# A two-layer transformer with a recurrent second block on one core: the gates' logarithm through sigmoid, and a head in 25 steps instead of 27

## The chip, the core and the metric

One core of a Trainium2 chip runs the whole program: TensorE (PE, matrix products into eight PSUM banks), VectorE (DVE), ScalarE (ACT, activation functions out of loadable tables), GpSimd (POOL) and SyncE (SP, which here only issues DMAs). Each engine runs its own list of instructions in order and waits on counting semaphores for the others. The metric is the device time of one execution in microseconds (us), as the median of several.

## What is computed

Tokens: 512, width 2048, float32. A first block has two attention layers. A second block projects to 16 units: 8 of an RWKV-7 kind ("rw") and 8 heads of an HGRN2 kind ("hg"), then an output projection and a layer norm. The change touches the hg heads alone:

```python
q, f_raw, i_in, z = jnp.split(hg, 4, axis=-1)
q = jax.nn.silu(q)
log_lb = jnp.log(jnp.maximum(lb, LB_FLOOR))
log_f = jnp.logaddexp(log_lb, jnp.log1p(-lb) + jax.nn.log_sigmoid(f_raw))
k = (1.0 - lb) * jax.nn.sigmoid(-f_raw)
o = _hgrn2_chunkwise(_heads(q), _heads(log_f), _heads(k), _heads(i_in))
o = o * lax.rsqrt(jnp.mean(o * o, -1, keepdims=True) + RMS_EPS_2)
return o.reshape(...) * g_norm_w * jax.nn.silu(z)
```

Both `log_sigmoid` and `logaddexp` need ln(1+exp(-|x|)), once for x = f_raw and once for x = the difference of the two arguments.

## The kernel before

**Products.** All weights stream in as slots of 128x1024 float32. ACT copies each slot into a rounded high part (L571) and DVE subtracts it for the low part (L739); TensorE then does three products for each tile: high by high, low by high, high by low (L280 to L282, or L284 to L286 where the activations are the other operand). A block is 16 steps of the contraction by 4 banks, so 64 tile steps of three 128x512 products, and eight slots. The text calls a tile step a point: block points run from 0 to 63. The blocks of the second half are, in order, rw0, wa, rw1, hg0, rw2, hg1, rw3, ..., hg5, rw7, hg6, hg7, out0 to out3. At a block's end DVE takes the four banks out (L1614 for rw, L1757 for hg, L1851 for out); the next block's first product into a bank waits for that (`bank_free`).

**Side work.** The arithmetic of an rw unit or an hg head is cut into small steps, and each step has a point. TensorE does a step's small products right after the tile step of its point. ACT and DVE run the steps in the same order, in half slots: those of points 8s to 8s+3, then the weight split of the slot s+2, then those of points 8s+4 to 8s+7. An hg head starts at point 1 of the block after its own and has 27 steps, m = 0 to 26, placed by

```python
def hg_at(h, m):
    rate = {UNITS - 2: 23, UNITS - 1: 20}.get(h, 45)
    return 64 * (BLOCK_OF["hg", h] + 1 - LANE0) + 1 + m * rate // 10
RW_K, HG_M = END + 6, 27
```

So heads 0 to 5 have a step each 4.5 points, head 6 one each 2.3, and head 7 one each 2.0. At one point the rw steps come ahead of the hg steps.

**A head.** m = 0: TensorE turns the input i, ACT does two sigmoids and copies the turned input out of its bank. m = 1: third sigmoid on ACT; DVE makes silu(q), |f| and the scaled k. m = 2: ACT's exp and ln (L1512, L1513). m = 3: four DVE operations (L1790 to L1793) to the next |x|. m = 4: exp and ln again. m = 5: sum and scan over time. m = 6 to 15: seven levels of a tree over time, and the diagonal: DVE makes differences (L1768, L1769), ACT their exp (L1548), DVE the mixes (L1775, L1776), TensorE the products (L1365, m = 8 to 15), DVE a masked copy of the result (L1224, `keep_where`). m = 16, 17: decayed k, turned (L1231) and copied (L1525). m = 18 to 21: four chunks of state (L1374, L1375, L1377; DVE's state update L1824; ACT's copy and sum of squares L1532, L1533). m = 22 to 26: norm, turn, gate, split and store.

**One shared bank.** The small products of both lanes, rw steps 0, 1, 2, 8 to 11 and 39 and the hg steps named, use bank 7 in turn (`D_BANK`): a product waits until the last user's readers are done. Of the rw steps, 8, 10 and 11 are turns (L1231) with an ACT copy behind (L1462), 9 is L1250 with DVE's L1693 behind, 2 is L1245 and 39 is L1259. The rw unit's first chunk products are L1276, each with two masked copies on DVE.

## Time and profile before

| | |
|---|---|
| median of 3 runs | 3149.29 us (3147.8 to 3150.74) |
| the profiled execution, its own time | 3149.93 us |
| its span | 3147.4 us |
| mean granted TensorE clock | 0.989 of full |
| second half, rw0 on | from about 1900 us of the span |

The profile gives each engine's busy time, each instruction's start and length, what an instruction's idle time ended with, and the clock granted to TensorE. Times inside the span are from its start. The ends of matmuls are modelled, and the start-to-start distance of two is the better measure of the pace.

### The profile page before, as it was taken

The numbers are of one execution on the slowest core, as the hardware profiler recorded it, in microseconds if no ns is written. First come the engines' busy times: TensorE is split into PE (matmuls) and PEld (weight loads), VectorE is DVE, ScalarE is ACT, GpSimd is POOL, SyncE is SP. The second block draws the span as 40 slices with busy tenths as digits, with TensorE's granted clock in tenths as the row PEclk, the third lists the DMA queues.
The fourth block names the chain that finished last, engine by engine and source line by source line (L and its number), as shares of the span: only waits on it lengthen the run. The fifth ranks groups of instructions, "written<-read, shape, count | busy, mean of one in ns | idle before, by whom it ended". The sixth has DMA issues, their size and how long they took to land.

```text
span 3147.4 us, 39360 instructions
## 1 busy us (share of the span) xinstructions
PE 3027.5 (96%) x15418; PEld 2426.4 (77%) x15418; DVE 1697.6 (54%) x2880; ACT 1214.8 (39%) x2131; POOL 283.5 (9%) x517
## 2 busy tenths in 40 slices
PE   9999999999989999999999989999999998989897
PEld 7778787878778877777778868787787877868786
DVE  6454545454533336556553364656666665565547
ACT  5343434343432324334333333434444343434422
POOL 0110101010100000000000002202022020203001
PEclk9999999999999999999999999999999999999899
DMA  4222222222234322222134322212222131224334
GB/s 163 74 81 81 81 81 81 81 81 81 81 108 147 104 84 68 74 67 65 63 118 142 116 82 79 89 54 89 74 69 89 61 96 54 89 68 142 134 128 154
DMA packets 86007, 288.99 MB, mean 92 GB/s; under 512 B 12080, under 2 KB 12720, under 8 KB 85568
## 3 DMA queue, kind: packets, MB, share of 16 engines
q1 hardware_dynamic: 69696, 243.66, 23.7%
q0 software_dynamic: 16128, 42.81, 4.4%
q8 instruction: 124, 2.03, 0.3%
q14 instruction: 59, 0.48, 0.1%
HBM read 261.13 MB, written 25.17 MB: 91 GB/s over the span
## 4 chain that ended last, share of the span: by engine, by line
PE 83%; DVE 9%; ACT 4%; issue 2%; DMA 1%; POOL 1%; DVEq 0%; ACTq 0%; SPq 0%; POOLq 0%
PE bank L280 15%; PE bank L282 14%; PE bank L281 14%; PE bank L284 7%; PE bank L286 7%; PE bank L285 7%; PE bank L1365 2%; PE bank L1296 1%; PE bank L1301 1%; ACT mc_split L571 1%; PE bank L337 1%; DVE mc_split L739 1%; PE bank L317 1%; PE bank L472 1%; PE bank L485 1%
## 5 line engine op out<-in xcount | busy, mean ns | idle before, releaser
L739 DVE TENSOR_TENSOR mc_split<-mc,mc_split 128x1024 fp32r<-128x1024 f32 x434 | 534.9, 1233 | 817.1 <-ACT mc_split L571 816.1
L280 PE MATMUL bank<-ma_split,mc_split 128*128 128x512 f32 x2304 | 957.3, 415 | 12.3 <-DVE ma_split L893 7.6
L282 PE MATMUL bank<-ma_split,mc_split 128*128 128x512 f32 x2304 | 905.9, 393 | 0.0
L281 PE MATMUL bank<-ma_split,mc_split 128*128 128x512 f32 x2304 | 902.2, 392 | 0.0
L571 ACT ACTIVATE mc_split<-mc 128x1024 fp32r<-128x1024 f32 x434 | 457.8, 1056 | 687.6 <-PE bank L284 364.3
L280 PEld LDWEIGHTS bank<-ma_split,mc_split 128*128 128x128 f32 x2304 | 436.5, 189 | 121.0 <-issue 48.7
L282 PEld LDWEIGHTS bank<-ma_split,mc_split 128*128 128x128 f32 x2304 | 434.8, 189 | 97.3
L281 PEld LDWEIGHTS bank<-ma_split,mc_split 128*128 128x128 f32 x2304 | 437.3, 190 | 78.9 <-issue 4.3
L284 PE MATMUL bank<-mc_split,ma_split 128*128 128x512 f32 x576 | 231.1, 401 | 5.0 <-DVE mb L1757 3.4
L286 PE MATMUL bank<-mc_split,ma_split 128*128 128x512 f32 x576 | 225.6, 392 | 0.0
L285 PE MATMUL bank<-mc_split,ma_split 128*128 128x512 f32 x576 | 225.2, 391 | 0.0
L284 PE MATMUL bank<-mc_split,mb_split 128*128 128x512 f32 x512 | 203.6, 398 | 1.0 <-DVE mc L976 1.0
L286 PE MATMUL bank<-mc_split,mb_split 128*128 128x512 f32 x512 | 201.1, 393 | 0.0
L285 PE MATMUL bank<-mc_split,mb_split 128*128 128x512 f32 x512 | 201.0, 393 | 0.0
L580 ACT ACTIVATE mc<-bank,stat 128x128 f32<-128x128 f32 (+3 forms) x128 | 67.6, 528 | 280.3 <-DVE stat L747 279.9
L284 PEld LDWEIGHTS bank<-mc_split,ma_split 128*128 128x128 f32 x576 | 109.1, 189 | 27.2 <-issue 6.6
L286 PEld LDWEIGHTS bank<-mc_split,ma_split 128*128 128x128 f32 x576 | 108.7, 189 | 23.6
L285 PEld LDWEIGHTS bank<-mc_split,ma_split 128*128 128x128 f32 x576 | 109.2, 190 | 20.7
L615 ACT ACTIVATE mc<-bank,stat 128x256 f32<-128x256 f32 (+1 forms) x128 | 55.8, 443 | 153.7 <-DVE stat L839 153.7
L284 PEld LDWEIGHTS bank<-mc_split,mb_split 128*128 128x128 f32 x512 | 97.3, 190 | 21.4 <-issue 1.9
L286 PEld LDWEIGHTS bank<-mc_split,mb_split 128*128 128x128 f32 x512 | 97.1, 190 | 20.7
L285 PEld LDWEIGHTS bank<-mc_split,mb_split 128*128 128x128 f32 x512 | 97.2, 190 | 19.5
(366 smaller groups left out, 3729.7 us busy)
## 6 DMA issues: line engine op xcount, KB each, us to landing
mc<-in_w SPq DMA_DIRECT2D x434, 512.0 KB, 3.5
x<-mc POOLq DMA_DIRECT2D x8, 1024.0 KB, 5.2
y<-mb_split SPq DMA_DIRECT2D x28, 256.0 KB, 2.7
ma_split<-y POOLq DMA_DIRECT2D x28, 256.0 KB, 4.3
mb<-in_xt SPq DMA_DIRECT2D x8, 512.0 KB, 9.9
mc<-in_x POOLq DMA_DIRECT2D x4, 1024.0 KB, 5.6
mc<-x POOLq DMA_DIRECT2D x4, 1024.0 KB, 6.5
mats<-mc POOLq DMA_DIRECT2D x32, 128.0 KB, 2.2
```

What stands on the lines that cost most here:

```text
L280: mm = pe.matmul(banks[j][:], wh[:, c], act_hi[:, kt, :], start=(kt == 0), stop=False)
L281: pe.matmul(banks[j][:], wl[:, c], act_hi[:, kt, :], start=False, stop=False)
L282: last = pe.matmul(banks[j][:], wh[:, c], act_lo[:, kt, :], start=False, stop=(kt == KT - 1))
L284: mm = pe.matmul(banks[j][:], act_hi[:, kt, c], wh, start=(kt == 0), stop=False)
L285: pe.matmul(banks[j][:], act_hi[:, kt, c], wl, start=False, stop=False)
L286: last = pe.matmul(banks[j][:], act_lo[:, kt, c], wh, start=False, stop=(kt == KT - 1))
L317: mm = pe.transpose(T_BANK[:, kb * P:(kb + 1) * P], prob[:, n % 2, kb * P:(kb + 1) * P], ident[:])
L571: act.activation(w_high[:, s % NH, :, :], w_raw[:, s % NR, :, :], ACT.Copy).then_inc(w_hi, 1)
L580: act.activation(prob[:, n % 2, 0:nk], S_BANK[n % 2][:, 0:nk], ACT.Exp, bias=nmax[:, k:k + 1], accum_out=rsum[:, k:k + 1]).then_inc(p_exp, 1)
L615: ins = act.activation(sprob[:, n % 2, e, 0:nk], S_BANK[e][:, 2 * P * (n % 2):2 * P * (n % 2) + nk], ACT.Exp, bias=nmax2[:, i + e:i + e + ...
L739: dve.tensor_tensor(w_low[:, s % NR, :, :], w_raw[:, s % NR, :, :], w_high[:, s % NH, :, :].bitcast(F32), ALU.subtract).then_inc(w_lo, 1)
L1365: mm = pe.matmul(to[:, c], lhs[:, c * P:(c + 1) * P], frm[:, c], start=True, stop=True)
```

## The change

ln(1+exp(-|x|)) was ln(1+e) with e = exp(-|x|), an exp and a ln. It becomes -ln(sigmoid(|x|)): a sigmoid and a ln, with the sign taken up by the DVE operations that follow. The gates' three sigmoids now stand between the two logarithms, as step m = 1, and go into the mix buffers. The absolute value of f is DVE's first step, m = 0, ahead of everything of the head. The logarithms are at m = 0 and m = 2 on ACT, the scan is at m = 3, and each later step has a number lower by two: the level products are m = 6 to 13, the turn of k m = 15, the chunks m = 16 to 19, the end m = 20 to 24. The distance of two steps becomes 4.8 points for heads 0 to 5, 2.4 for head 6, 2.1 for head 7.

```diff
-                rate = {UNITS - 2: 23, UNITS - 1: 20}.get(h, 45)
+                rate = {UNITS - 2: 24, UNITS - 1: 21}.get(h, 48)
                 return 64 * (BLOCK_OF["hg", h] + 1 - LANE0) + 1 + m * rate // 10
-            RW_K, HG_M = END + 6, 27
+            RW_K, HG_M = END + 6, 25
...
             def hg_act(act, st, h, m):
+                if m in (0, 2):
+                    act.wait_ge(h_lf, 2 * h + m // 2 + 1)
+                    st(act.activation(hl, hl, ACT.Sigmoid))
+                    act.activation(hl, hl, ACT.Ln).then_inc(h_ln, 1)
                 if m == 0:
-                    act.wait_ge(h_in, 4 * h + 4)
-                    act.activation(he, hqs, ACT.Sigmoid).then_inc(h_sig, 1)
-                    act.activation(hk, hf, ACT.Sigmoid, scale=-1.0).then_inc(h_sig, 1)
                     d_wait(act, "hg", h, 0)
                     act.activation(hitm, D_BANK[:], ACT.Copy).then_inc(d_free, 1)
                 if m == 1:
-                    act.activation(hkd, hz, ACT.Sigmoid).then_inc(h_sig, 1)
-                if m in (2, 4):
-                    act.wait_ge(h_lf, 2 * h + m // 2)
-                    st(act.activation(hl, hl, ACT.Exp, scale=-1.0))
-                    act.activation(hl, hl, ACT.Ln, bias=1.0).then_inc(h_ln, 1)
-                if m == 6:
+                    act.wait_ge(h_in, 4 * h + 4)
+                    if h:
+                        d_wait(act, "hg", h - 1, 13)
+                    act.activation(mix[0], hqs, ACT.Sigmoid).then_inc(h_sig, 1)
+                    act.activation(hk, hf, ACT.Sigmoid, scale=-1.0).then_inc(h_sig, 1)
+                    act.activation(mix[1], hz, ACT.Sigmoid).then_inc(h_sig, 1)
+                if m == 4:
                     level_exp(act, h, 0)
...
             def hg_dve(dve, st, h, m):
+                if m == 0:
+                    for j in range(4):
+                        dve.wait_ge(bank_free[j], freed(BLOCK_OF["hg", h] + 1, j))
+                    dve.scalar_tensor_tensor(hl, hf, -1.0, hf, ALU.mult, ALU.max).then_inc(h_lf, 1)
                 if m == 1:
-                    dve.wait_ge(h_sig, 3 * h + 2)
-                    st(dve.tensor_tensor(hqs, hqs, he, ALU.mult))
-                    dve.scalar_tensor_tensor(hl, hf, -1.0, hf, ALU.mult, ALU.max).then_inc(h_lf, 1)
-                    st(dve.tensor_scalar(hk, hk, lb[OML], None, ALU.mult))
+                    dve.wait_ge(h_ln, 2 * h + 1)
+                    st(dve.scalar_tensor_tensor(hb, hf, 0.0, hl, ALU.min, ALU.add))
+                    st(dve.tensor_scalar(hl, hb, lb[L1M], lb[LLB], ALU.add, ALU.subtract))
+                    st(dve.tensor_scalar(hb, hb, lb[L1M], lb[LLB], ALU.add, ALU.max))
+                    dve.scalar_tensor_tensor(hl, hl, -1.0, hl, ALU.mult, ALU.max).then_inc(h_lf, 1)
                 if m == 2:
                     dve.wait_ge(h_sig, 3 * h + 3)
-                    st(dve.scalar_tensor_tensor(hz, hz, hpar[:, h, 1:2], hkd, ALU.mult, ALU.mult))
+                    st(dve.tensor_tensor(hqs, hqs, mix[0], ALU.mult))
+                    st(dve.tensor_scalar(hk, hk, lb[OML], None, ALU.mult))
+                    st(dve.scalar_tensor_tensor(hz, hz, hpar[:, h, 1:2], mix[1], ALU.mult, ALU.mult))
                 if m == 3:
-                    dve.wait_ge(h_ln, 2 * h + 1)
...
-                if m == 5:
                     dve.wait_ge(h_ln, 2 * h + 2)
-                    st(dve.tensor_tensor(hf, hf, hl, ALU.add))
-                    st(dve.tensor_tensor_scan(hb, reset, hf, 0.0, ALU.mult, ALU.add))
+                    st(dve.tensor_tensor(hl, hb, hl, ALU.subtract))
+                    st(dve.tensor_tensor_scan(hb, reset, hl, 0.0, ALU.mult, ALU.add))
```

**Place 1, the end of block rw3 on VectorE (head 1; the same at the end of rw2 to rw7).** L739 is the last weight split, L1611 (before) and L1614 (after) the memset ahead of the take of the four banks, L1224 a masked copy of a head's product. Before:

```order
L1224 COPY_PREDICATED mb<-lmaskt,bank 128x8x32
L739 TENSOR_TENSOR mc_split<-mc,mc_split 128x1024
L1611 MEMSET mb 128x4
L1614 TENSOR_TENSOR mb<-bank,mc 128x512 x4
L1617 TENSOR_TENSOR mb<-mb 128x2048
L1619 SCALAR_TENSOR_TENSOR mb<-mb,mc 128x512 x4
L1224 COPY_PREDICATED mb<-lmaskt,bank 128x4x64
```

Now:

```order
L1224 COPY_PREDICATED mb<-lmaskt,bank 128x4x64
L739 TENSOR_TENSOR mc_split<-mc,mc_split 128x1024
L1224 COPY_PREDICATED mb<-lmaskt,bank 128x512
L1614 MEMSET mb 128x4
L1617 TENSOR_TENSOR mb<-bank,mc 128x512 x4
L1620 TENSOR_TENSOR mb<-mb 128x2048
L1622 SCALAR_TENSOR_TENSOR mb<-mb,mc 128x512 x4
```

The head's last product (the diagonal, 128x512) had point 4 of the next block and now has point 63, so its masked copy moved from behind the take to right ahead of it.

**Place 2, the start of head 1 on ScalarE (block rw3).** L1507 (before) and L1509 (after) copy the turned input out of the shared bank; L571 is a weight split. Before:

```order
L1462 ACTIVATE mc<-bank 128x512
L1504 ACT_TABLE_LOAD
L1504 ACTIVATE mb<-mb 128x512
L1505 ACTIVATE mb<-mb 128x512
L1507 ACTIVATE mb<-bank 128x512
L571 ACTIVATE mc_split<-mc 128x1024
```

Now:

```order
L1462 ACTIVATE mc<-bank 128x512
L1505 ACT_TABLE_LOAD
L1505 ACTIVATE mb<-mb 128x512
L1506 ACT_TABLE_LOAD
L1506 ACTIVATE mb<-mb 128x512
L1509 ACTIVATE mb<-bank 128x512
L571 ACTIVATE mc_split<-mc 128x1024
```

A table load and the sigmoid and ln of |f| came ahead of the copy in place of two gate sigmoids. Over the whole program ScalarE has 134 table loads before and 126 now, one fewer for each head.

**Place 3, points 12 to 14 of block hg2 on TensorE (head 1's later steps).** L1242 is the rw step 1, L1245 the rw step 2. Before:

```order
L1242 MATMUL bank<-mc 128x512
L280 MATMUL bank<-ma_split,mc_split 128x512
L281 MATMUL bank<-ma_split,mc_split 128x512
L282 MATMUL bank<-ma_split,mc_split 128x512
L1231 MATMUL bank<-ident,mb 128x128 x3
L280 MATMUL bank<-ma_split,mc_split 128x512
L281 MATMUL bank<-ma_split,mc_split 128x512
L282 MATMUL bank<-ma_split,mc_split 128x512
L1245 MATMUL bank<-mb,small 128x512
```

Now:

```order
L1242 MATMUL bank<-mc 128x512
L280 MATMUL bank<-ma_split,mc_split 128x512
L281 MATMUL bank<-ma_split,mc_split 128x512
L282 MATMUL bank<-ma_split,mc_split 128x512
L1375 MATMUL bank<-mb 128x128
L1377 MATMUL bank<-mb 128x128
L280 MATMUL bank<-ma_split,mc_split 128x512
L281 MATMUL bank<-ma_split,mc_split 128x512
L282 MATMUL bank<-ma_split,mc_split 128x512
L1245 MATMUL bank<-mb,small 128x512
```

The turn of k moved up to point 9, and the first chunk of the state, whose results DVE and ACT both read, stands at point 13 in its place.

## Rows read from the trace of the kernel before

**Rows 1.** The page: busy time of each engine, share of the span, instructions.
```profile
PE 3027.5 (96%) x15418; PEld 2426.4 (77%) x15418; DVE 1697.6 (54%) x2880; ACT 1214.8 (39%) x2131; POOL 283.5 (9%) x517
```

**Rows 2.** TensorE's waits: line, releaser, us in total, times, longest.
```profile
PE bank L1365 <- DVE mb L1776: 14.0, 2, 7.4
```

**Rows 3.** Timeline, head 7's diagonal: start, us, engine, line, [idle before <-releaser].
```profile
2971.77 1.05 PE L1365 MATMUL bank<-mb 128*128 128x128 f32 x8
2972.97 0.74 DVE L1224 COPY_PREDICATED mb<-lmaskt,bank 128x512 f32<-128x512 uint8 x1 [1.89 <-PE bank L1365]
```

**Rows 4.** Timeline, ends of blocks rw6 (2611) and rw7 (2759).
```profile
2611.62 0.06 DVE L1611 MEMSET mb<- 128x4 f32 x1
2611.73 1.89 DVE L1614 TENSOR_TENSOR mb<-bank,mc 128x512 f32<-128x512 f32 x3
...
2612.57 0.47 PE L280 MATMUL bank<-ma_split,mc_split 128*128 128x512 f32 x1 [1.23 <-DVE mb L1614]
...
2759.37 0.47 PE L280 MATMUL bank<-ma_split,mc_split 128*128 128x512 f32 x1 [0.48 <-DVE mb L1614]
```

**Rows 5.** Timeline, start of head 1.
```profile
2127.17 0.69 DVE L1710 TENSOR_TENSOR mb<-mb 128x512 f32<-128x512 f32 x1
...
2128.05 0.58 ACT L1507 ACTIVATE mb<-bank 128x512 f32<-128x512 f32 x1
2128.68 1.12 PE L1250 MATMUL bank<-mb,small 128*128 128x512 f32 x2 [1.59 <-ACT mb L1507]
```

**Rows 6.** Timeline, start of head 2: chunk products and their masked copies.
```profile
2270.51 1.21 DVE L739 TENSOR_TENSOR mc_split<-mc,mc_split 128x1024 fp32r<-128x1024 f32 x1
2271.95 1.36 DVE L1224 COPY_PREDICATED mc<-tril,bank 128x512 f32<-128x512 uint8 x2 [0.24 <-PE bank L1276]
...
2276.58 1.13 PE L1276 MATMUL bank<-mc 64*128 64x256 f32 x8 [0.48 <-DVE mc L1224]
```

**Rows 7.** Timeline, points 12 to 14 of block hg2, and a release of bank 7.
```profile
2209.21 1.22 DVE L1655 TENSOR_TENSOR_SCAN mb<-mc,mb 128x512 f32<-128x512 f32 x1
...
2210.07 1.12 PE L1245 MATMUL bank<-mb,small 128*128 128x512 f32 x2
...
2795.36 0.34 DVE L1824 SCALAR_TENSOR_TENSOR mb<-mb,bank 128x128 f32<-128x128 f32 x1
2796.33 0.66 PE L1231 MATMUL bank<-ident,mb 128*128 128x128 f32 x4 [3.67 <-ACT mb L1533]
```

**Rows 8.** Timeline, TensorE's stalls at heads 0 and 4, and its pace behind one.
```profile
2049.62 1.85 PE L1365 MATMUL bank<-mb 128*128 128x128 f32 x8 [2.66 <-DVE mb L1224]
...
2052.12 0.63 PE L282 MATMUL bank<-ma_split,mc_split 128*128 128x512 f32 x1
2052.55 0.63 PE L280 MATMUL bank<-ma_split,mc_split 128*128 128x512 f32 x1
...
2655.07 0.49 PE L1374 MATMUL bank<-mb 128*128 128x128 f32 x2 [1.90 <-ACT mb L1533]
2659.36 1.11 PE L1231 MATMUL bank<-ident,mb 128*128 128x128 f32 x4 [2.87 <-ACT mb L1533]
```

**Rows 9.** Table by stretch: us, busy time by engine, granted TensorE clock, DMA share, GB/s.
```profile
2920.00:2931.00 11.00, 7.56 (x29) 6.41 (x28) 4.29 (x9) 3.09 (x5) 3.66 (x6) 0.69 0.69 232
```

**Rows 10.** Timeline, head 7's take and TensorE's stall on it.
```profile
2919.59 0.69 DVE L1845 TENSOR_TENSOR mb_split<-mb,mb_split 128x512 fp32r<-128x512 f32 x1
...
2923.01 2.48 DVE L1757 TENSOR_TENSOR mb<-bank,mc 128x512 f32<-128x512 f32 x4 [2.54 <-DMA y<-mb_split]
2923.85 0.76 PE L284 MATMUL bank<-mc_split,ma_split 128*128 128x512 f32 x1 [3.44 <-DVE mb L1757]
```

**Rows 11.** Timeline, head 6's first product, behind its chain.
```profile
2858.26 1.08 PE L1365 MATMUL bank<-mb 128*128 128x64 f32 x4 [6.55 <-DVE mb L1776]
```

**Rows 12.** ScalarE's table loads by line: count, busy us, mean ns.
```profile
L1512 ACT ACT_TABLE_LOAD x16 | 20.5, 1283 | 0.3
L1513 ACT ACT_TABLE_LOAD x16 | 20.5, 1283 | 0.3
```

More of the change, by code:

```diff
@@ L1164, in programs @@
             D_USES = {("rw", k): 1 for k in (0, 1, 2, *range(PART_B, CHUNKS), END + 3)}
-            D_USES |= {("hg", m): 1 for m in (0, *range(8, 16), 17, 24)} | {("hg", m): 1 + (m < 21) for m in range(18, 22)}
+            D_USES |= {("hg", m): 1 for m in (0, *range(6, 14), 15, 22)} | {("hg", m): 1 + (m < 19) for m in range(16, 20)}
             D_BEFORE, D_INDEX = {}, {}
@@ L1355, in hg_pe @@
                     turn4(pe, D_BANK, hi_).then_inc(d_done, 1)
-                if 8 <= m < 16:
-                    lv = m - 8
+                if 6 <= m < 14:
+                    lv = m - 6
                     if lv < LEVELS:
@@ L1366, in hg_pe @@
                     mm.then_inc(d_done, 1)
-                if m == 17:
+                if m == 15:
                     pe.wait_ge(h_kd, 2 * h + 2)
                     turn4(pe, D_BANK, hkd, NCH - 1).then_inc(d_done, 1)
-                if 18 <= m < 22:
-                    c = m - 18
+                if 16 <= m < 20:
+                    c = m - 16
                     pe.wait_ge(h_s, NCH * h + c + 1)
@@ L1379, in hg_pe @@
                     mm.then_inc(d_done, 1)
-                if m == 24:
+                if m == 22:
                     pe.wait_ge(h_ready, h + 1)
@@ L1520, in hg_act @@
                     level_exp(act, h, 1)
-                if 7 <= m < 12:
-                    level_exp(act, h, m - 5)
-                if m == 17:
-                    d_wait(act, "hg", h, 17)
+                if 5 <= m < 10:
+                    level_exp(act, h, m - 3)
+                if m == 15:
+                    d_wait(act, "hg", h, 15)
                     act.activation(hkdtm[:, 0:SEQ - CH], D_BANK[:, 0:SEQ - CH], ACT.Copy).then_inc(d_free, 1)
-                if 18 <= m < 22:
-                    c = m - 18
+                if 16 <= m < 20:
+                    c = m - 16
                     if c < NCH - 1:
@@ L1533, in hg_act @@
                     act.activation(hkd[:, 0:P], D_BANK[:, 0:P], ACT.Square, accum_out=hss[:, c:c + 1]).then_inc(d_free, 1)
-                if m == 22:
-                    d_out(act, "hg", h, 21)
+                if m == 20:
+                    d_out(act, "hg", h, 19)
                     act.activation(hroot, hss, ACT.Sqrt, bias=eps[HGRN_EPS], scale=1.0 / P).then_inc(h_root, 1)
-                if m == 25:
+                if m == 23:
                     act.wait_ge(y_h, h + 1)
@@ L1803, in hg_dve @@
                     dve.memset(hs_, 0.0).then_inc(h_s, 1)
-                if m == 6:
+                if m == 4:
                     level_in(dve, 1, h)
-                if 7 <= m < 14:
-                    level_mix(dve, m - 7, h)
-                if 7 <= m < 12:
-                    level_in(dve, m - 5, h)
-                if 8 <= m < 16:
+                if 5 <= m < 12:
+                    level_mix(dve, m - 5, h)
+                if 5 <= m < 10:
+                    level_in(dve, m - 3, h)
+                if 6 <= m < 14:
                     d_wait(dve, "hg", h, m)
-                    lv, to, frm = m - 8, att, four(D_BANK[:])
+                    lv, to, frm = m - 6, att, four(D_BANK[:])
                     if lv < LEVELS:
@@ L1815, in hg_dve @@
                     keep_where(dve, to, level_mask(lv), frm).then_inc(d_free, 1)
-                if m == 16:
+                if m == 14:
                     dve.wait_ge(h_exp, 3 * h + 3)
@@ L1819, in hg_dve @@
                     dve.tensor_tensor(hkd, hkd, hk, ALU.mult).then_inc(h_kd, 1)
-                if 18 <= m < 21:
-                    c = m - 18
+                if 16 <= m < 19:
+                    c = m - 16
                     d_wait(dve, "hg", h, m)
@@ L1827, in hg_dve @@
                     dve.sem_inc(d_free, 1)
-                if m == 23:
+                if m == 21:
                     dve.wait_ge(h_root, h + 1)
@@ L1833, in hg_dve @@
                     dve.tensor_tensor(h3, h3, hrstd.unsqueeze(2).broadcast_to([P, NCH, P]), ALU.mult).then_inc(h_ready, 1)
-                if m == 24:
-                    d_wait(dve, "hg", h, 24)
+                if m == 22:
+                    d_wait(dve, "hg", h, 22)
                     dve.tensor_tensor(hz, D_BANK[:], hz, ALU.mult).then_inc(y_h, 1)
@@ L1838, in hg_dve @@
                     dve.sem_inc(d_free, 1)
-                if m == 26:
+                if m == 24:
                     dve.wait_ge(y_h_hi, h + 1)
```

4 lines of the change are left out of this document (removed).

## The prediction

> **What bounds the kernel now.** I read the page first: TensorE is busy for 96% of the span, VectorE for 54%, ScalarE for 39% [rows 1]. So work taken from ScalarE or VectorE is worth nothing by itself, and a TensorE stall added or removed is worth its length. Next came TensorE's waits, and then the timeline around each start and end of a head. The stalls that heads cause are few: two before the first level product of heads 6 and 7, 14.0 us together, the longer one 7.4 [rows 2]; the wait for head 7's take, 3.44 [rows 10]; waits for bank 7 at heads 0, 4 and 5 of 2.66, 1.90, 2.87 and 3.67 [rows 7, 8]. Behind a long stall the clock is lower: after the 2.66 two high products start 0.43 apart [rows 8], which is the 1.2 GHz level, and the 11 us around the 3.44 stall had a mean granted clock of 0.69 [rows 9]. At the 2.4 GHz level I take about 0.23 for a product, a little over half of 0.43, and so 0.69 for a point of three. By the tail of products still slow I count 1.7 us lost behind the 2.66 stall and 3.1 behind the 3.44 one.
>
> **Method.** The profiled execution took 3149.93, 2.5 more than its span and 0.6 more than the median. Every term below is added to 3149.93; plus is slower.
>
> **What is removed.** One exp, one load and some ScalarE time go from each head. A load takes 1283 ns and the exp and the ln of a pair have one each, 16 and 16 for eight heads [rows 12]; now the second pair shares its sigmoid table with the gates. In heads 0 to 5 the log chain ends well ahead of its products, so nothing comes of it there: TensorE doesn't wait on it. Only heads 6 and 7 could gain.
>
> The Trainium skill ("ScalarE: Activation LUTs", sections "Table sets: the hidden batching unit" and "Rules for kernel authors") says that exp and ln can share one table set and need one load, not two. By it the old pair would be the cheap one, and sigmoid with ln, in two sets, the dear one: a load more for each pair, not one fewer for each head. The trace disagrees, with 16 loads at each of the two lines, and I keep the rows.
>
> **A. Ends of blocks rw2 to rw7 (place 1): +10.3.** The diagonal of heads 0 to 5 now stands at point 63, and its masked copy right ahead of the take of the banks. Head 7 shows such a diagonal in full: product at X = 2971.77, copy at X+1.20, 0.74 long [rows 3]. The memset then starts near X+1.9 and the take 0.11 later, at X+2.0; the next block's first product follows a take by 0.84 (2611.73 to 2612.57) [rows 4], at X+2.83. Without the diagonal in the way TensorE would go on at X+0.8. That is 2.0 us at each of six ends, 12.0; the idle there now goes, 1.23 and 0.48 at the two ends that have any [rows 4]. 12.0 - 1.7 = 10.3. Ends: if DVE's copy of the diagonal fell behind the take nothing would be added, but order fixes it ahead, so I bound it by 1.2 to 2.8 per end, 7 to 15.
>
> **B. Start of head 1 (place 2): +4.7.** TensorE's L1250 waits for the copy out of bank 7, which ended at 2128.63 and let it start at 2128.68 after 1.59 idle [rows 5]. Now the copy stands behind |f| (0.69 on DVE, free at 2127.86 behind L1710 [rows 5]), a sigmoid, a table load and a ln. 2127.86 + 0.69 + 0.6 + 1.28 + 0.6 + 0.6 = 2131.6: 3.1 later. Behind it the second step's load and three sigmoids delay the rw lane's copies of bank 7 by 0.7, and the lane's masked chunk copies come 0.9 later. In the other heads the first product of the head is far from an rw step, and the copy has room. Between 2 and 6.
>
> **C. Start of head 2: +2.2.** Here the rw chunks run beside the head: the masked copies (1.36 for two) follow a split of 1.21, and TensorE already waits 0.48 on them [rows 6]. |f| puts 0.69 ahead, ScalarE's first step is longer, and m = 1 has four DVE operations (2.7) where three (2.0) stood. I take +1.5 and +0.7. Between 0 and 4.
>
> **D. Point 13 (place 3): +4.8.** The rw step 2 (L1245) now follows the first state chunk in bank 7, and that chunk's DVE reader stands behind the rw scan. For head 1 the scan ends at 2210.43, and a release through the reader takes 0.97 more (its start to TensorE's [rows 7]): 2211.40, where L1245 now starts at 2210.07: 1.33. The same working gives 0.35 to 1.35 for the six heads, 4.8 together. Below, 0 if DVE gets to the reader before the scan; above, 8.
>
> **E, F. Small ones: +2.0.** Head 3's turn stands directly behind the rw step 9 in bank 7: one release, 0.97 [rows 7], so +1.0. At heads 4 and 5 L1343 waits for a pushed-back DVE copy, +0.5 each, an estimate.
>
> **G. Clock: +3.5.** Head 1's idle of 1.59 + 3.1 = 4.7 in one piece is longer than the 2.66 that lost 1.7 by the clock, and two more places may join. Twice 1.75; between 0 and 15, if each of the six new ends cost it too.
>
> **H. The last two heads: -0.9.** Head 6: ScalarE and DVE reach the first level product at the same time as before, near 2858.3 [rows 11]; the log chain would be 2 us shorter, but the weight split of point 4 now falls into it, 1.2 on DVE [rows 6] and about as much on ScalarE. TensorE however arrives four points (19 to 15) or 2.7 us earlier, so its idle of 6.55 [rows 11] grows to 9.3: +2.7, and +0.8 for the clock. Head 7's take: its wait is for a DMA out of a buffer that L1845 fills at 2919.59, 3.4 ahead of the take [rows 10]. L1845 now stands ahead of the last split, near 2915.9, so DMA is done at the block's end: -2.5 of idle, and -3.1 by the clock. Head 7's own chain from its take is 5.5 us shorter (one load of 1.28, two gate sigmoids and three DVE operations out of it, and a split passed), TensorE again arrives 2.7 earlier, and the 3.1 of slow pace that had covered chain are gone: -5.5 + 2.7 + 3.1 = +0.3. A masked copy of level 1 behind a split gives +0.9. Sum 2.7 + 0.8 - 5.6 + 0.3 + 0.9 = -0.9. Between -7 and +6.
>
> **I. Stalls that go: -7.5.** Head 0's 2.66 [rows 8] and the 1.7 behind it are replaced by a wait near 1.6 for the bank at point 9: -2.8. Head 4's 1.90 and 2.87 [rows 8] and their clock go since the chunks no longer meet the rw lane's steps there, while about 2.6 comes back at the rw step 9: -4.7. Head 5's 3.67 [rows 7] stays. Between -11 and -2.
>
> **Sum.** 10.3 + 4.7 + 2.2 + 4.8 + 2.0 + 3.5 - 0.9 - 7.5 = +19.1, so 3149.93 + 19.1 = **3169**.
>
> **Rivals.**
> - *Faster.* The boundary costs nothing: the masked copy gets in during the tail of the products, because their ends are modelled and the four banks are in truth read only after the last product. What is left of the change is then I and head 7's take, -2.8 - 4.7 - 5.6 = -13, 3137. For it speaks that the rw blocks' ends now have DVE idle; against it the order, which puts a copy behind the product and ahead of the take at six ends. It needs A below 1 us per end and B to D mostly hidden. 7%.
> - *No change.* A comes at the low end (1.2 per end, 5.5 in all), D at 2, C at 0, G at 0, and the gains as worked out: 5.5 + 4.7 + 2 + 2 - 8.4 = +5.8, and down to 0 with B at its low end. 3150 to 3156. 13%.
> - *More of the clock.* The new idles at the block ends bring the 1.2 GHz level each time: six times 1.7 more, 10, gives 3179, and with the high ends of B and D 3186. For: each end already follows a dense stretch, and 2.66 was enough at head 0. Against: the existing 1.23 and 0.48 ends left no slow tail. 20%.
> - *The page's rule* of shared sets: two loads more per head, in the chains of heads 6 and 7 alone, up to four times 1.28 or +5 on top, 3174. The rows at L1512 and L1513 leave it 1%.
> - *It doesn't do what it says*: the order has 126 loads against 134, so a load per head does go. No chance of its own.
>
> **How the numbers follow.** Forecast near 3169: 59%; more of the clock: 20% and the rule 1%, both slower; no change 13%; faster 7%. 0.2% is 6.3 us, about what a measurement can tell. Slower 0.80, same 0.13, faster 0.07. The range of eight in ten leaves out the faster case and the lower part of no change at one end, and the top of the clock case at the other: 3154 to 3186.
>
> **What would show it right or wrong.** A: at the ends of rw2 to rw7 TensorE's first product waits near 2 us on the take, right behind a diagonal of 128x512. B: L1250 idle 4.7 behind the copy at head 1. D: L1245 idle 0.3 to 1.35 at point 14. H: waits on the mixes of 9.3 and near 7.6 at heads 6 and 7 in place of 6.55 and 7.4, and no 3.44 at head 7's take. I: no 2.66 at head 0, no 1.90 and 2.87 at head 4. 126 table loads. Wrong if the block ends show no idle behind the diagonal; if idle at heads 6 and 7 shrinks, since then the shorter log chain is worth what I gave away; or if TensorE's busy time grows by more than 5 us, which would be the clock case.

## The result, and the profile after

The changed kernel takes 3167.85 us, the median of 5 runs (3167.45 to 3169.27); before took 3150.39 (3147.8 to 3151.48) in the same number. The ratio is 1.0057, with a 95% interval of 1.0045 to 1.007: slower by 17.5 us, where 19 was forecast. The profiled execution took 3169.27 and spans 3167.5. Of all the timed executions below, one of the kernel with the diagonal and the first chunk moved took 5011.4 us at a mean granted clock of 0.554, and it is left out of that kernel's median and ratio.

The page of the changed kernel, busy time by engine:

```profile
PE 3027.3 (96%) x15418; PEld 2424.8 (77%) x15418; DVE 1697.9 (54%) x2880; ACT 1204.2 (38%) x2123; POOL 281.8 (9%) x517
```

Beside [rows 1]: ScalarE lost 10.6 us and eight instructions, the table loads. TensorE's busy time is the same to 0.2. The span grew by 20.1 with no work added, so idle time is what to look for. Up to the take of rw0, where the two programs are the same, this profile is 2.6 ahead of before's (the take starts at 1902.12 against 1904.70), so the second half alone grew by 22.6. Summing all rows of the view of TensorE's waits gives 102.7 us for before and 123.2 for after, 20.5 more. That leaves some 2 to 3 us of the second half that no wait of the view shows; it stays open. The largest rows of after, and those of the places that the prediction spoke of (line, releaser, us in total, times, longest):

```profile
PE bank L1365 <- DVE mb L1779: 15.4, 4, 9.4
PE bank L280 <- DVE mb L1617: 10.6, 6, 1.8
...
PE bank L1343 <- DVE mc L1752: 7.3, 4, 2.9
PE bank L1245 <- ACT mb L1536: 5.3, 6, 1.3
...
PE bank L1250 <- ACT mb L1509: 4.5, 1, 4.5
...
PE bank L1365 <- DVE mb L1224: 4.2, 4, 1.6
```

Two of these rows name their places. The take of an rw block holds TensorE six times for 1.77 (10.6), where before had two waits of together 1.7 ([rows 4]); the six waits at the rw step 2 (5.3) are new. The first row answers to [rows 2].

**An rw block's end.** Timeline of after, end of rw6; it answers to [rows 4]:

```profile
2628.84 1.11 PE L1365 MATMUL bank<-mb 128*128 128x128 f32 x8
2629.04 0.29 DVE L1744 COPY mc<-bank 128x128 f32<-128x128 f32 x1 [1.94 <-PE bank L1311]
2630.10 0.72 DVE L1224 COPY_PREDICATED mb<-lmaskt,bank 128x512 f32<-128x512 uint8 x1 [0.77 <-PE bank L1365]
2630.77 0.06 DVE L1614 MEMSET mb<- 128x4 f32 x1
2630.88 1.89 DVE L1617 TENSOR_TENSOR mb<-bank,mc 128x512 f32<-128x512 f32 x3
2631.72 0.47 PE L280 MATMUL bank<-ma_split,mc_split 128*128 128x512 f32 x1 [1.77 <-DVE mb L1617]
```

From the diagonal to the masked copy 1.26, to the take 2.04, to the next product 2.88: the forecast had 1.20, 2.0 and 2.83.

**The rw step 2.** Timeline of after, point 13 and 14 of block hg6:

```profile
2800.14 1.23 DVE L1658 TENSOR_TENSOR_SCAN mb<-mc,mb 128x512 f32<-128x512 f32 x1
...
2801.61 0.34 DVE L1828 SCALAR_TENSOR_TENSOR mb<-mb,bank 128x128 f32<-128x128 f32 x1
2801.98 0.28 ACT L1535 ACTIVATE mb<-bank 128x128 f32<-128x128 f32 x1 [1.96 <-DVE mb L1828]
2802.16 0.27 ACT L1536 ACTIVATE mb<-bank 128x128 f32<-128x128 f32 x1
```

The chunk's reader stands behind the rw scan on VectorE, ScalarE's two behind that, and the next user of bank 7 behind them: TensorE's L1245 starts at 2802.57, 0.96 after the reader, where [rows 7] had 0.97.

**The start of head 1.** Timeline of after; it answers to [rows 5]:

```profile
2125.41 0.68 DVE L1786 SCALAR_TENSOR_TENSOR mb<-mb 128x512 f32<-128x512 f32 x1
2126.13 0.63 ACT L1505 ACTIVATE mb<-mb 128x512 f32<-128x512 f32 x1 [1.52 <-DVE mb L1786]
2126.77 1.28 ACT L1506 ACT_TABLE_LOAD   x1
2128.07 0.63 ACT L1506 ACTIVATE mb<-mb 128x512 f32<-128x512 f32 x1
2128.60 0.58 ACT L1509 ACTIVATE mb<-bank 128x512 f32<-128x512 f32 x1
2129.23 2.07 PE L1250 MATMUL bank<-mb,small 128*128 128x512 f32 x2 [4.52 <-ACT mb L1509]
```

The chain is |f|, sigmoid, load, ln, copy, product, and TensorE idles 4.52 where it had idled 1.59. The load costs 1.30 from its start to the next ACTIVATE's. The Trainium skill ("ScalarE: Activation LUTs", section "What ACT_TABLE_LOAD costs") gives 1.283 for the load and about 1.38 for a drain with it, 2.66 for a switch; the load agrees, the drain isn't seen here.

The granted clock follows the idle. The table by stretch (last four columns: idle left out, granted clock, DMA share, GB/s), first after, then before, same 7 us:

```profile
2128.00:2135.00 7.00, 4.90 (x16) 3.15 (x16) 3.55 (x6) 2.89 (x5) 0.00 (x0) 0.76 0.01 2
```

```profile
2128.00:2135.00 7.00, 5.45 (x26) 4.08 (x27) 4.90 (x7) 4.08 (x8) 0.00 (x0) 1.00 0.01 2
```

0.76 is a mix of the 1.2 and the 2.4 GHz level behind the 4.52 idle; 1.00 is the upper level throughout.

**The last two heads.** Timeline of after; they answer to [rows 10, 11] and the 7.4 of [rows 2]:

```profile
2877.55 1.73 PE L1365 MATMUL bank<-mb 128*128 128x64 f32 x7 [9.36 <-DVE mb L1779]
...
2938.80 0.69 DVE L1849 TENSOR_TENSOR mb_split<-mb,mb_split 128x512 fp32r<-128x512 f32 x1
...
2942.93 2.47 DVE L1760 TENSOR_TENSOR mb<-bank,mc 128x512 f32<-128x512 f32 x4
...
2943.76 0.47 PE L284 MATMUL bank<-mc_split,ma_split 128*128 128x512 f32 x1 [0.32 <-DVE mb L1760]
...
2956.27 0.49 PE L1322 MATMUL bank<-mc 128*128 128x128 f32 x2 [2.55 <-DVE mc L1744]
...
2964.93 1.40 PE L1365 MATMUL bank<-mb 128*128 128x64 f32 x8 [3.85 <-DVE mb L1779]
...
2970.60 1.11 PE L1365 MATMUL bank<-mb 128*128 128x64 f32 x8 [1.61 <-DVE mb L1224]
```

Head 6: 9.36 in place of 6.55. The take of head 7 finds its DMA landed, 4.1 after the subtraction, and TensorE idles 0.32 in place of 3.44. Head 7's block gives it back: 2.55, 3.85, 1.61 in place of one wait of 7.43. The 2.55 is a product of the rw lane (L1322), the other two are the head's.

### The profile page after: what moved, and what is told of

It reads as the page before. It is cut to its first block, busy times and chain, and to the rows that moved or that the text cites. A ratio compares the mean times of both kernels' runs of the same rounds, so it can differ in the third digit from the quotient of the medians.

```text
span 3167.5 us, 39368 instructions
## 1 busy us (share of the span) xinstructions
PE 3027.3 (96%) x15418; PEld 2424.8 (77%) x15418; DVE 1697.9 (54%) x2880; ACT 1204.2 (38%) x2123; POOL 281.8 (9%) x517
## 4 chain that ended last, share of the span: by engine, by line
PE 83%; DVE 10%; ACT 4%; issue 2%; POOL 0%; DMA 0%; DVEq 0%; ACTq 0%
PE bank L280 15%; PE bank L282 14%; PE bank L281 14%; PE bank L284 7%; PE bank L286 7%; PE bank L285 7%; PE bank L1365 2%; PE bank L1296 1%; PE bank L1301 1%; DVE mc_split L739 1%; PE bank L337 1%; ACT mc_split L571 1%; PE bank L317 1%; PE bank L472 1%; PE bank L485 1%
## 5 line engine op out<-in xcount | busy, mean ns | idle before, releaser
L280 PE MATMUL bank<-ma_split,mc_split 128*128 128x512 f32 x2304 | 956.9, 415 | 21.3 <-DVE mb L1617 10.6
L739 DVE TENSOR_TENSOR mc_split<-mc,mc_split 128x1024 fp32r<-128x1024 f32 x434 | 535.3, 1234 | 811.4 <-ACT mc_split L571 809.8
L571 ACT ACTIVATE mc_split<-mc 128x1024 fp32r<-128x1024 f32 x434 | 457.6, 1056 | 708.9 <-PE bank L284 364.4
```

The costliest lines, as they stand in the source:

```text
L280: mm = pe.matmul(banks[j][:], wh[:, c], act_hi[:, kt, :], start=(kt == 0), stop=False)
L571: act.activation(w_high[:, s % NH, :, :], w_raw[:, s % NR, :, :], ACT.Copy).then_inc(w_hi, 1)
L739: dve.tensor_tensor(w_low[:, s % NR, :, :], w_raw[:, s % NR, :, :], w_high[:, s % NH, :, :].bitcast(F32), ALU.subtract).then_inc(w_lo, 1)
```

## The experiments

The kernels were timed in four groups, each with the kernel before on the same chip; the changed kernel's 3167.85 comes from its own comparison above. Before's median moved between 3148.38 and 3150.7 from group to group, so a difference across groups is given in the medians and also against each group's own before. Timed runs of one kernel spread over 3 to 10 us (before's in one group over 17), with mean granted clocks from 0.985 to 0.993. Beside the medians two sums over the profiled execution are given. The wait sum is the sum of all rows of the view of TensorE's waits (before 102.7, after 123.2). The slow time is how long TensorE was busy at the lower level of its clock in the second half (1900 to 3100 us of the span): 32.5 in before, 31.5 in after. A product starts each 0.43 at that level and each 0.23 at the upper one, so slow time costs near half its length.

### The new arithmetic at the old places

```diff
-                rate = {UNITS - 2: 24, UNITS - 1: 21}.get(h, 48)
+                rate = {UNITS - 2: 23, UNITS - 1: 20}.get(h, 45)
+                m += 2 * (m > 2)
                 return 64 * (BLOCK_OF["hg", h] + 1 - LANE0) + 1 + m * rate // 10
```

> The new arithmetic with the old places: rates 45, 23, 20, and every step from m = 3 on at the point that m + 2 had. Theory (the 20 us lie in the places): the 1.77 idles at the six block ends and the 5.3 at L1245 go; left are the start of head 1 (L1250 idle near 4.5 in place of 1.6) and of head 2 (+1), and at heads 6 and 7 a chain that is 2 to 4 us shorter: 3147 to 3155, about 3151. Rival (the 20 us lie in the new sequence inside a head, its copy behind two logarithm steps and its heavier steps): at least 3160.

Measured: 3156.88 (3152.04 to 3160.49, 10 runs), before 3148.38, ratio 1.0023 (1.0013 to 1.0032). Wait sum 105.6. The 1.77s and the waits at L1245 are gone, head 1 waits 4.51, 0.87, 0.50 and 1.65, head 6's wait is 4.60: the waits are as expected, the time is 2 us above the range. Two things of the trace bear on it. One is a wait on a DMA of the rw lane through the chip's memory, on which TensorE waited 0.97 in the profile of before:

```profile
2585.12 1.97 PE L1292 MATMUL bank<-ident,mc 128*128 128x128 f32 x8 [5.47 <-DMA mc<-inv]
```

The other is the clock: the slow time is 52.7, where before has 32.5, and costs some 10 us. One of the added slow stretches, the row of this kernel first and before's second, each right behind the same wait of TensorE (1.89 and 1.90 at the product whose line in before is L1343; columns as above):

```profile
2372.00:2379.00 7.00, 7.00 (x34) 6.28 (x35) 1.84 (x3) 1.98 (x7) 0.00 (x0) 0.76 0.01 1
```

```profile
2368.00:2375.00 7.00, 6.72 (x44) 6.09 (x45) 2.00 (x4) 2.30 (x8) 0.00 (x0) 1.00 0.06 10
```

The same wait was followed by the lower level once and not the other time. With 2.7 of waits the 10 account for the 12.3 us by which this profile's second half is longer. Its run was one of the slowest (3159.59; the quickest took 3152.04), but the clock is in the median too: the median run has 0.988 where before's has 0.990, which over 3150 us is worth some 6 us, an estimate. So with the places most of the extra waits go (20.5 us become 2.9), but in the medians only half of the time (17.5 become 8.5), and most of what is left is clock. Why this kernel meets the lower level more often isn't shown.

### The old arithmetic at the new places

```diff
-                rate = {UNITS - 2: 23, UNITS - 1: 20}.get(h, 45)
-                return 64 * (BLOCK_OF["hg", h] + 1 - LANE0) + 1 + m * rate // 10
+                rate = {UNITS - 2: 24, UNITS - 1: 21}.get(h, 48)
+                return 64 * (BLOCK_OF["hg", h] + 1 - LANE0) + 1 + ((m - 2) * rate // 10 if m > 4 else 3 * m * rate // 50)
```

> The old arithmetic with the new places: each step from m = 5 on stands at the point where the changed kernel has m - 2, and m = 0 to 4 are spread over the points ahead. Theory (places): near 2.0 idle at each of the six block ends, 5.3 at L1245, the idle ahead of head 6's first product 9 or more, L1250 at head 1 back near 1.6: 3162 to 3175, about 3167. Rival (sequence inside a head): 3150 to 3154.

Measured: 3169.11 (3166.33 to 3176.53, 4 runs), ratio 1.0068 (1.0052 to 1.0084). Wait sum 121.8. Its waits on the take and at the rw step 2:

```profile
PE bank L280 <- DVE mb L1614: 10.6, 6, 1.8
PE bank L1245 <- ACT mb L1533: 5.3, 6, 1.3
```

The same two rows as in the changed kernel, with none of its arithmetic: the places alone make a slowdown as large. The edit also sets the old head's first five steps closer together than in either kernel, which bears on head 1: L1250 is back at 1.59, though a masked copy of the lane now holds TensorE for 4.04, so that head 1 waits 6.5 in all; head 6's wait is 11.45, longer than with the new arithmetic by 2.1, which is what the shorter logarithm chain is worth there.

### The diagonal one point later

```diff
-                return 64 * (BLOCK_OF["hg", h] + 1 - LANE0) + 1 + m * rate // 10
+                return 64 * (BLOCK_OF["hg", h] + 1 - LANE0) + 1 + m * rate // 10 + (h < 6 and m == 13)
```

> The changed kernel, the diagonal (m = 13) of heads 0 to 5 one point later, so at point 0 of the next block and its masked copy behind the take. Theory (the copy ahead of the take holds TensorE): the six idles of 1.77 go, 10.6 us, less what stood there before (1.2 and 0.5): 3167.9 - 9.5 = about 3158. Rival (TensorE would wait for the take there anyway, or the wait moves to the product of point 0, as the bank's last reader is as late): under 3 us, 3165 or more.

Measured: 3157.76 (3152.66 to 3160.82, 6 runs), ratio 1.0031 (1.0019 to 1.0044), 10.1 below the changed kernel's median where 9.5 was expected, or 8.1 if each is taken against the before of its own comparison. Wait sum 113.2, 10.0 less. Of six waits on the take two are left, those that before had:

```profile
PE bank L280 <- DVE mb L1617: 1.7, 2, 1.2
```

One small product moved by one point is about half of the slowdown.

### The copy out of bank 7 first

```diff
             def hg_act(act, st, h, m):
+                if m == 0 and h < 6:
+                    d_wait(act, "hg", h, 0)
+                    act.activation(hitm, D_BANK[:], ACT.Copy).then_inc(d_free, 1)
                 if m in (0, 2):
...
-                if m == 0:
+                if m == 0 and h >= 6:
```

> The changed kernel, the copy out of bank 7 at m = 0 (L1509) of heads 0 to 5 ahead of the sigmoid and ln of |f| on ScalarE. Theory (L1250 at head 1 waits for that copy): its idle of 4.5 falls to 1.6 or less, and the lane's later waits shrink by about 1: 3167.9 - 3.5 = about 3164. Rival (the lane is late anyway and only the name of the releaser changes): within 1 us of 3168.

Measured: 3173.5 (3168.51 to 3175.73, 4 runs), ratio 1.0076 (1.0061 to 1.0091). Wait sum 123.0. Not faster, and outside both expectations. The wait at L1250 is gone, and the next step of the lane waits instead, as its ScalarE part stands behind the load, the ln and a weight split:

```profile
2127.24 1.04 ACT L571 ACTIVATE mc_split<-mc 128x1024 fp32r<-128x1024 f32 x1
2128.18 0.76 ACT L1473 ACTIVATE mb<-bank,mc 128x512 f32<-128x512 f32 x1
...
2129.00 0.55 PE L1231 MATMUL bank<-ident,mb 128*128 128x128 f32 x3 [2.71 <-ACT mb L1473]
```

At head 1 the waits fall from 7.5 to 4.9. The rest is lost again in pieces: a new 0.94 at head 0, 0.8 at the level products of heads 3 to 5 (2.13, 1.94 and 1.31 where after had 2.82, 1.81 and none), 0.7 at heads 6 and 7. That the median is 5.6 above the changed kernel's isn't explained by these waits. The two ratios' intervals overlap, and the runs' clocks are lower, 0.988 to 0.990 against 0.990 and 0.991, which by the estimate above is worth about as much.

### The first state chunk behind the rw step 2 as well

```diff
-                return ... + (h < 6 and m == 13)
+                return ... + (h < 6 and m == 13) + 2 * (h < 6 and m == 16)
```

> On top of the diagonal one point later (median 3157.8, TensorE's idle at L1245 0.92, 1.09, 0.46, 0.52, 1.00, 1.28, together 5.3): the first state chunk (m = 16) of heads 0 to 5 two points later, from point 13 to 15, behind the rw step 2. Theory (term D, the chunk's readers hold bank 7): those six idles go and nothing takes their place, 5.3 us: near 3152.5. Rival (the chunk now waits for rw step 2's reader in the same bank, so the idle only changes its line): within 2 us of 3157.8.

Measured: 3149.13 (3147.23 to 3150.42, nine runs; 3149.43 with the tenth, of 5011.4), before 3150.7, ratio 0.9998 (0.9988 to 1.0007): level with before. Wait sum 105.9, 7.3 less than the one above. The row of L1245 is gone from the waits, and nothing new stands at L1375. The step is 8.6 in the medians (10.2 if each is taken against its own before) where 5.3 was expected; 2.1 of the rest is a wait of head 7 that was 3.16 there and is 1.06 here, which the edit, of heads 0 to 5, doesn't touch.

### Heads 6 and 7 at the old places

```diff
-                rate = {UNITS - 2: 24, UNITS - 1: 21}.get(h, 48)
+                rate = {UNITS - 2: 23, UNITS - 1: 20}.get(h, 48)
+                m += 2 * (m > 2 and h >= 6)
```

> The changed kernel, heads 6 and 7 alone with the places of before from m = 3 on (rates 23 and 20). Theory (TensorE's earlier arrival cancels the shorter chain): idle ahead of head 6's first product 9.4 falls to 4.6, the one at head 7's take rises from 0.3 to 3.4, the later ones of head 7 fall from about 8.2 to 4.3; in all 18.1 of idle becomes 12.3: 3167.9 - 4 = about 3164. Rival (the whole 1.1 gain of log chain is lost whatever the places): within 2 us of 3168.

Measured: 3167.03 (3163.59 to 3173.03, 4 runs), ratio 1.006 (1.0045 to 1.0075). Wait sum 117.6, 5.6 less, and each wait is the expected one: 4.71 at head 6's first product, 3.45 at the take, 2.56, 1.46 and 0.24 later. The median shows 0.8 of it. Two things in the trace bear on the rest. The slow time is 36.5, 5.0 more than after's, and gives back 2.5: slow stretches stand behind the take (2944) and behind the rw lane's product in the same block (2958). And code that the kernels share ran slower: VectorE's first take of rw0 started at 1902.12 in the profile of after and at 1905.08 in this one. The second half is 3.8 shorter. By the trace the move gains, by four timed runs it can't be told.

### Heads 0 to 5 start later

```diff
-                rate = {UNITS - 2: 24, UNITS - 1: 21}.get(h, 48)
+                rate = {UNITS - 2: 23, UNITS - 1: 20}.get(h, 45)
+                m += 2 * (m > 2 or h < 6)
```

> The new arithmetic with every step m of heads 0 to 5 at the point that m + 2 had before, so that a head starts at point 10 and not 1; heads 6 and 7 with the old places from m = 3 on. Theory (what the new arithmetic costs is the start of heads 1 and 2 among the rw lane's steps, 7.5 us of idle at head 1 where before had 3.4; at the old places it was the only large cost left): head 1's idle falls to 3 or less and head 2's below 2, total 5 less than with the start at point 1, whose median was 3156.9 and whose lowest 3152.0: near 3149, 3144 to 3152, level with before or a little under it. Rival (the two ScalarE steps with their loads hold the lane wherever they stand): 3154 or more.

Measured: 3154.48 (3149.73 to 3158.68, 8 runs), ratio 1.001 (0.9996 to 1.0025). Wait sum 101.3, below before's 102.7. The time is where the rival had it, and the theory's step failed: at the start of head 1 the wait at L1250 is gone, but TensorE waits 0.87 and then 4.03 on the lane's masked copy, 4.9 where 3 or less was expected. The slow time is 52.8 against 32.5, some 10 us, which with 1.4 less of waits makes the 8.5 by which this profile's second half is longer. It is the slowest of the eight runs; the median run's clock is 0.9875 against 0.989, some 5 us by the estimate above, and so covers the 3.8 in the medians. Neither theory had the clock in it.

### Head 1 alone starts later

```diff
+                if h == 1 and m < 3:
+                    return 64 * (BLOCK_OF["hg", h] + 1 - LANE0) + 10 + 2 * m
```

> The changed kernel, with head 1's first three steps at points 10, 12 and 14 and not 1, 5 and 10, behind the rw steps 9, 10, 11 and 39 (points 2 to 6). Putting the copy ahead of the first logarithm only moved the wait to the next rw step (2.7 at L1231, total idle as before). Theory (it is the queue on ScalarE and DVE, whole steps of the head ahead of whole rw steps, that TensorE waits for): the 4.5, 0.9, 0.5 and 1.6 at head 1 shrink to 2 in all: -5, 3163. Rival (bank 7 alone, so that the rw steps find it late still): within 2 us of 3168.

Measured: 3168.94 (3168.52 to 3171.53, 4 runs), ratio 1.0067 (1.005 to 1.0083), within the rival's range. Wait sum 121.6, 1.6 less. The wait only moved, to the lane's masked copy, which stands behind a weight split of VectorE that waits for ScalarE's, which stands behind the head's logarithm:

```profile
2135.75 1.28 ACT L1508 ACT_TABLE_LOAD   x1
2137.04 0.63 ACT L1508 ACTIVATE mb<-mb 128x512 f32<-128x512 f32 x1
2137.58 0.58 ACT L1511 ACTIVATE mb<-bank 128x512 f32<-128x512 f32 x1
2138.05 1.04 ACT L571 ACTIVATE mc_split<-mc 128x1024 fp32r<-128x1024 f32 x1
...
2139.13 1.22 DVE L739 TENSOR_TENSOR mc_split<-mc,mc_split 128x1024 fp32r<-128x1024 f32 x1 [4.07 <-ACT mc_split L571]
2140.28 1.33 DVE L1226 COPY_PREDICATED mc<-tril,bank 128x512 f32<-128x512 uint8 x2
```

So it was neither bank 7 alone nor the order of two steps. Sigmoid, load and ln of |f| are one piece of ScalarE work that begins with a wait for VectorE, and what of the lane stands behind it is late. Head 1's waits are 7.5 in the changed kernel, 4.9 in either other order that was tried, 3.4 before, and 6.5 with the old exp, load and ln set closer. That the piece is the cause is read from these orders; no run takes it away.

### All three moves, and two more edits

The diagonal and the chunk as above, and heads 6 and 7 at the old places:

> The diagonal and the first chunk moved as before (median 3149.4), and heads 6 and 7 with the old places from m = 3 on. Theory (independent terms): the last-heads move took 5.8 us of TensorE idle (head 6's first product 9.4 to 4.7, head 7's take 0.3 to 3.4, head 7's products 8.2 to 4.3), so 3149.4 - 4 = about 3145.5, below before. Rival (its timed gain over the changed kernel was 0.8 in the medians, so the clock behind the 3.4 idle at the take gives it back): 3148 to 3151.

Measured: 3147.16 (3143.53 to 3151.63, 11 runs), before 3148.78, ratio 0.9996 (0.9987 to 1.0005). Wait sum 103.0. 2.0 below the kernel without the last move, or level with it if both are taken against the before of their groups: neither expectation was met. The theory's 4 was too much: head 7's waits in the kernel without the move were already down to 2.53, 2.26 and 1.06.

With head 1's first steps later as well:

> As the one with all three moves, and head 1's first three steps at points 10, 12 and 14. Theory (at head 1 idle only falls from 7.5 to 4.9, as the lane's masked copy waits 4.0 on the head's VectorE work instead): 1 to 3 below the one without it. Rival (the late start costs clock or later waits as much): the same within 1 us.

Measured: 3144.67 (3140.47 to 3148.26, 11 runs), ratio 0.9987 (0.9978 to 0.9996). 2.5 below, as the theory had it, though the intervals of the two ratios overlap; wait sum 101.5, 1.5 less. In the changed kernel the same edit showed nothing in four runs.

With head 6's last steps earlier in place of that:

```diff
+                if h == 6 and m > 19:
+                    return 64 * (BLOCK_OF["hg", h] + 1 - LANE0) + 1 + m * 24 // 10
```

> As the one with all three moves, and head 6's last steps (m = 20 to 24) at the places of the changed kernel, points 49 to 58, so that its last subtraction stands ahead of the last weight split of the block. Theory (head 7's take waits for the DMA behind that subtraction): the 3.4 idle at the take falls to 0.3 and the slow stretch behind it goes, 3 to 5 below the one without it, near 3141.5. Rival (head 7's products wait for the chain from its take; TensorE just arrives earlier): under 1 us.

Measured: 3141.61 (3138.85 to 3144.65, 11 runs), ratio 0.9977 (0.9968 to 0.9986). 5.5 below the one without it, and below both kernels. Wait sum 99.8, 3.2 less; the slow time is 23.1 against 26.8, and the stretch behind the take (2927) is gone. The take and TensorE behind it, first in the kernel without the edit, then with it:

```profile
2921.29 0.69 DVE L1850 TENSOR_TENSOR mb_split<-mb,mb_split 128x512 fp32r<-128x512 f32 x1
2924.71 1.89 DVE L1761 TENSOR_TENSOR mb<-bank,mc 128x512 f32<-128x512 f32 x3 [2.53 <-DMA y<-mb_split]
```

```profile
2915.03 0.68 DVE L1852 TENSOR_TENSOR mb_split<-mb,mb_split 128x512 fp32r<-128x512 f32 x1
2919.16 2.47 DVE L1763 TENSOR_TENSOR mb<-bank,mc 128x512 f32<-128x512 f32 x4
```

Measured from the block's last weight split (L739, at 2920.15 and then 2917.70), the subtraction moved from 1.14 behind its start to 2.67 ahead, 3.8 earlier, and TensorE's and VectorE's waits for its DMA are gone.

### Head 6's last steps earlier, in the kernel before

```diff
                 rate = {UNITS - 2: 23, UNITS - 1: 20}.get(h, 45)
+                if h == 6 and m > 21:
+                    return 64 * (BLOCK_OF["hg", h] + 1 - LANE0) + 1 + (m - 2) * 24 // 10
```

> The kernel before with its old arithmetic in 27 steps, only head 6's last five steps (m = 22 to 26) at points 49 to 58, so that its last subtraction stands ahead of the last weight split. Theory (the take's 3.4 wait and the slow pace behind it come from that place alone and have nothing to do with the logarithm): idle at the take 3.4 to 0.3, head 7's own wait of 7.4 grows by less than 2 since its chain starts with the take: -3 to -5 against before, near 3144.5; what the kernel with all moves has beyond that (3141.6) is what the new arithmetic and its places are worth. Rival (head 7's chain takes it all): within 1 us of before.

Measured: 3145.66 (3140.06 to 3149.1, 11 runs), before 3149.88, ratio 0.9988 (0.9979 to 0.9997): 4.2 below. TensorE's waits at the take and at head 7's first product:

```profile
2927.54 0.47 PE L284 MATMUL bank<-mc_split,ma_split 128*128 128x512 f32 x1 [0.32 <-DVE mb L1759]
...
2951.82 1.94 PE L1367 MATMUL bank<-mb 128*128 128x64 f32 x8 [7.43 <-DVE mb L1778]
```

0.32 for 3.44, and 7.43 as before: head 7's chain starts with its take, so it moved along. So the gain doesn't need the new logarithm. What is left for the new arithmetic with its mended places is 0.9977 against 0.9988; the intervals overlap, so it may be worth 3.5 us or nothing.

## Why the prediction was right, and where it was off

The forecast was +19.1, the span shows +20.1, its second half alone +22.6, and the medians +17.5. By its terms, with TensorE's idle and the clock (half of the slow time) apart:

| term | forecast | shown |
|---|---|---|
| A, block ends | +10.3 | 10.6 - 1.7 = +8.9; taking it away gained 10.1 in the medians, 8.1 against its own before |
| B, head 1 | +4.7 | 7.5 - 3.4 = +4.2 |
| C, head 2 | +2.2 | 2.8 - 2.0 = +0.8 |
| D, point 13 | +4.8 | +5.3 |
| E, F | +2.0 | 0.8 at head 3's turn, 1.5 at L1343: +2.3 |
| H, heads 6 and 7, idle | +1.4 | 19.2 - 18.0 = +1.2 |
| I, stalls that go, idle | -3.3 | head 0 -1.8, head 4 -2.8, head 5 -1.1: -5.7 |
| not forecast | 0 | level products of heads 3 and 4, +3.7; two waits of 0.5 and 0.7; three small waits of before that went, -1.8 |
| all idle | +22.1 | +20.2 |
| G, clock at new waits | +3.5 | 1.7 at head 1, 1.6 at 2785: +3.3 |
| clock in H | -2.3 | head 6 +1.0, take -3.3, head 7's products +1.7: -0.6 |
| clock in I | -4.2 | head 0 -1.7, head 4 -2.5, head 5 +1.0: -3.2 |
| all clock | -3.0 | -0.5 |

**A and D** were read right in place, cause and size, and removing both on the chip took their waits out and brought the time to that of before. A was sized at 2.0 an end and is 1.77: TensorE would have gone on at X+1.1, not X+0.8. A's lower bound was given as 7; six ends of 1.2 less the 1.7 are 5.5, as the rivals have it. A and D were worked out from instruction lengths and the order alone, with a row of another place for each link; that worked.

**B** had the right wait (4.7 forecast, 4.52 shown). Its cause was put too narrowly. The prediction had the copy out of bank 7 behind the logarithm; with the copy first, and with the head started later, 4.9 us of waits stood at head 1 all the same. The piece of ScalarE work behind which the lane stands is the likelier cause, and its place among the lane's steps only picks who waits.

**C** was right in kind at the masked copies: TensorE's waits on them go from 0.48 to 0.88 and 1.07, +1.5 of the 2.2. What it left out is that the 0.7 at head 2's first level product goes.

**The clock.** G was right: head 1's long idle brought the lower level and cost 1.7, and one more place joined, behind a wait of 2.9 at L1343; none of the six waits of 1.77 did. The slow time that was to go at heads 0, 4 and at head 7's take went, too. The step that failed is in H and I: the slow time at head 7's products wasn't expected to grow, and grew by 3.4, behind the waits of 3.85 and 1.61, and that at head 5 grew by 1.9. So the clock gave back 0.5 and not 3.0.

**Luck.** The idle came out 1.9 lower than forecast, the clock 2.5 higher, and the level products of heads 3 and 4 (+3.7), which the prediction didn't have, are made up for by C and by I's larger gain. Against the second half's +22.6 the forecast is 3.5 short. The main waits were right, but that the total is this near is partly luck.

**H** gave "near 7.6" for head 7; it was four waits, 2.55, 3.85, 1.61 and 0.22, 8.2 together. The head's own chain, from its take to its first level product, went from 28.3 to 22.0 us, 6.3 shorter where 5.5 was forecast. What the forecast didn't have is the 2.55: the rw lane's L1322 waits for a copy on VectorE (L1744), the copy stands behind a weight split that waits 2.00 for ScalarE's, and ScalarE's starts 10.8 after the take, behind the head's two first steps, loads and ln among them. With the old arithmetic and no stall at the take (the last experiment) it starts 7.2 after the take, and the same product doesn't wait. Head 6's 9.3 was right, 9.36. That TensorE's earlier arrival takes back what the shorter chain gives is shown by the two crossed kernels: at the old places head 6's wait is 4.71 with the new arithmetic, 1.8 under before's 6.55, and the new places add 4.7 to it with the new arithmetic and 4.9 with the old (11.45).

**What was missing:** with the steps 4.8 points apart, the first level product stands where heads 3 and 4 have not finished their mixes. Timeline of after at head 3:

```profile
2443.08 1.08 PE L1365 MATMUL bank<-mb 128*128 128x64 f32 x8 [1.54 <-DVE mb L1779]
...
2448.91 1.11 PE L1365 MATMUL bank<-mb 128*128 128x64 f32 x8 [1.28 <-DVE mb L1224]
```

The prediction said that in heads 0 to 5 the chain ends well ahead of its products; at these two it doesn't. The old arithmetic at the same places has 1.06 and 0.74 there, and the new one at the old places none, so it takes both.

Of the rivals, "faster" needed the block ends to cost nothing and "no change" needed 1.2 an end; 1.77 ruled out both. "More of the clock" has the slow time against it, 31.5 for 32.5, and none behind the block ends. The load count fell by eight, so the rival of shared table sets had no part in it.

## What to carry to other kernels

When a chain of side steps gets shorter, look first at which points its products then fall on: one small product at a block's last point, with its reader ahead of the take that frees the banks, was about half of this slowdown, and moving it by one point gave it back. Before freeing a resource that an engine is seen to wait for, ask what is queued behind the holder on its engine, since the wait may only change its name. And look for the step that a DMA hangs on: 3.4 us of wait at a take went by moving a subtraction ahead of one weight split, in either version of the arithmetic.

## What the runs showed of the hardware

A wait sum can fall while the time rises: the kernel whose heads start later idles 1.4 us less than before and takes 3.8 more, with 52.8 us of slow time against 32.5. The same wait of 1.9 us at L1343 was followed by the lower level in one kernel and not in another. The granted clock is therefore worth its own look in each comparison of a few us; ten runs of one kernel lay between 3152.04 and 3160.49 us, with mean clocks of 0.989 for the quickest and 0.985 for the slowest. A DMA out and back through memory (mc<-inv) held TensorE for 0.97 us in the profile of before, and for 2.65 in that of the same kernel with head 6's last steps earlier, an edit that comes some 300 us behind it. And the same code ahead of rw0's take brought that take to between 1899.74 and 1905.08 us of the span over the fourteen profiles, so spans of single profiles can't be compared to better than a few us. Most of that spread is the clock again: TensorE's slow time ahead of the take is 6.6 to 6.8 us in the two earliest profiles and 15.9 to 17.1 in the four latest.
